# Squared signs from ScalarE in the top-k selections, one more search round in gate job 5, and weight pieces two jobs ahead

## The chip, the cores and the metric

One core of one Trainium2 chip. The metric is the device time of one execution in microseconds (us); lower is better. Three executions of the kernel before took 1292.65, 1290.57 and 1292.19 us, median 1292.19.

## The reference, cut to what matters

A trunk of two layers on 1024 tokens of width 1024, in float32. Layer 0 is latent attention, layer 1 sparse attention with a top-k index; each ends with an output projection and a gated embedding. The change lies in layer 1, from its q projection to the first attention rows:

```python
q, k, v, qi, ki, wi, z = jnp.split(h @ w_in, DSA_SPLITS, axis=-1)
score = jnp.einsum('bqhk,bqh->bqk', jax.nn.relu(logits), wi * (IDX_HEADS ** -0.5))
score = jnp.where(causal[None], score, -jnp.inf)
_, idx = lax.top_k(score, top_k)          # top_k = 256 of up to 1024 keys
...
return (o * jax.nn.silu(z)) @ w_out
```

So each query row needs the set of its 256 best keys; among equal scores the lower index wins. Rows of the first two 128-token tiles have at most 256 keys and need no selection, so six tiles (t = 2 to 7, with (t+1)*128 keys) are searched.

## The kernel before, in words

A planner, `plan()`, lists steps in one order, and each engine walks that list and issues its own part of each step, in order. So the list is the program order of every engine at once, and a step that an engine takes late holds up all that stands behind it on that engine. SyncE (SP) issues all transfers, also in list order.

**Projections of layer 1.** The input projection goes by chunks of 512 output columns: small ones, then kv, q (two chunks, `for i in (3, 4)`), z (two chunks, `z_chunk(1, 5, ...)` and `z_chunk(1, 6, ...)`). A chunk has 8 weight pieces of 128 rows (d = 0 to 7) and 8 jobs. A job is 24 matmuls: 8 pieces times 3 products (L2050, L2051, L2052) of high and low halves. TensorE writes job results in turn into the four PSUM banks of ring A (0 to 3), and a bank is free again when VectorE has read it: by the rotation for q (L1681 to L1686) and by the multiplication with the row scale for z (L1813). The sixteen gate (z) jobs of the two z chunks are called k = 0 to 15 here.

**Weight pieces.** For each piece SP issues a load into one of three slots of `raw` (L1260), GpSimd (POOL) casts it into the high half (L1398) and subtracts to get the low half (L1401). `ahead(chunk, job)` puts the pieces of the next chunk in the list: pieces 0 and 1 with job 0, piece job + 1 with each later job. The load stands on SP ahead of the same job's store, and behind the store of the job before, which waits for VectorE's rotation, or for ScalarE's Silu (L1578).

**The search.** For every row the 256th best score is found bit by bit, in 32 rounds for the six tiles together. A round is the step `bit` (ScalarE: three Sign passes with a sum over tiles 5, 6, 7, L1560; VectorE: three counting passes over tiles 2, 3, 4, L1945) and the step `bit_end` (VectorE: two small operations, L1953 and L1961, that make the next candidate, for which the next round waits on both engines). Each kv, q and z job brings a round, whose VectorE counts come before the job's own read of PSUM; one kv job and the gate jobs in `TWO_ROUNDS` bring a second. The 32nd round is that of gate job 7. Then comes `last_step` (VectorE only, L1966 to L1989), in gate job 8, which signals the thresholds (`thr`).

**The selections.** `sel` runs once per tile, in the order of `SELECT` (6, 4, 7, 3, 5, 2): five of them with gate jobs 9 to 13, the sixth (t = 2) after the first two attention rows in job 14. On VectorE: `is_equal` of score and threshold (L1999), a running sum of it by `tensor_tensor_scan` (L2000), the number still needed (`need`, L2002), and the comparison that overwrites the scores by the selection (L2004). On ScalarE: the Sign of threshold minus score into a side buffer with its sum (L1570).

**The first attention rows.** In gate job 14 TensorE does the scores S of head 0 for row tiles 6 and 7. The first, S6, takes banks 2 and 3, and needs the split of k (`split4` to kT in job 12, VectorE L1673) and the multiplication of gate job 12. The second, S7, takes banks 0 and 1 and needs the multiplication of gate job 14. VectorE reduces each (L2022), ScalarE takes Exp (L1642), POOL normalises (L1433, L1434). Gate job 15 follows on TensorE, then the rest of the attention.

Lines that the steps touch: `TWO_ROUNDS` L57, `ahead` L170, `z_chunk` L252, the q loop L819, `after_bits` L839, `z_extra` L848, ScalarE's `sel` L1563, VectorE's `sel` L1991.

Of the kernel before, what the change touches and what calls it, by code (L numbers as in the profile page):

```python
# [19 lines left out]
ALU = mybir.AluOpType  # L20
ACT = mybir.ActivationFunctionType
F32 = mybir.dt.float32
# [5 lines left out]
P = 128  # L28
# [3 lines left out]
KD = D // P  # L32
CW = 512
# [20 lines left out]
SEARCH = [2, 3, 4, 5, 6, 7]  # L54
ACT_TILES = [5, 6, 7]
KV_EARLY = 3
TWO_ROUNDS = (1, 3)  # L57
MASKS = [0, 1, 4, 5, 2, 3, 6, 7]
SELECT = [6, 4, 7, 3, 5, 2]
TWO_PI = 2 * np.pi  # L60
# [12 lines left out]
def two_pi_parts():  # L73
# [25 lines left out]
             "x2_st", "ph_ld", "st0", "st1", "cs_st", "cs_ld", "t2_ld", "k0_ld", "lat_ld", "pe_st0", "pe_st1", "pe_ld0", "pe_ld1", "qi_ld0", "qi_ld1", "out_st"])  # L99
PLAIN_SEMS = ["a_full", "b_full", "hi", "lo", "sq", "rstd", "xn", "w", "zs", "rot_in", "rot",  # L100
              "xadd", "sg", "pp", "relu", "sc", "nb", "ex", "pn", "og", "stage", "trig",
              "consts", "ones", "strip", "xsq", "xacc", "tok_ms", "tok_rs", "dg_hi", "dg_lo", "rb", "zr", "gr", "xt", "xsum", "mk", "vcopy", "found", "thr", "sgn", "widx", "w_hi", "w0", "fk", "tally", "cand", "pool_chain", "dve_chain", "fin", "k_low"]


class Step:
# [3 lines left out]
def plan():  # L109
# [57 lines left out]
            return None  # L167
        return split_at[g - RAW_SLOTS if g - RAW_SLOTS >= KD else g % RAW_SLOTS]

    def ahead(chunk, job):  # L170

        for d in ([0, 1] if job == 0 else [job + 1] if job + 1 < KD else []):
            w(chunk, d)

    def small_piece(kind, res, k, **kw):
# [23 lines left out]
    def next_chunk(lay, i):  # L199
        at = [c[:2] for c in CHUNKS].index((lay, i)) + 1  # L200
        return CHUNKS[at] if at < len(CHUNKS) else None
# [50 lines left out]
    def z_chunk(lay, i, base, prefetch=True, extra=None):  # L252
        for job in range(8):
            st = search_begin() if lay else None
            if prefetch:
                ahead(next_chunk(lay, i), job)
            slot = job % 2
            if lay == 0:
                proj(lay, i, job, ["zr"], {"zr": 1, "zs": 1, "z_st%d" % slot: 1}, slot=slot, base=base)
            else:  # L260
                proj(lay, i, job, ["zr"], {"zr": 1, "zs": 1, "z_st%d" % slot: 1}, slot=slot, base=base, rb=rows_at[job // 4],
                     side_read=now["found"], ring="B" if base and job == 7 else "A")
                gate_free[slot] = now["z_st%d" % slot]
                search_end(st)
            if extra:
                extra(8 * (base // CW) + job)
# [551 lines left out]
            search()  # L818
    for i in (3, 4):  # L819
        for t in range(T):  # L820
            ahead(next_chunk(1, i), t)
            slot = t % 2
            st = search_begin()
            rope_job(1, i, t, slot, extra_inc={"st%d" % slot: 1}, base=(i - 3) * CW, st_before=now["st%d" % slot])
            search_end(st)
# [11 lines left out]
    first_q = {}  # L837

    after_bits = [("last_step", {"thr": 1}, {})]  # L839
    after_bits += [("sel", {"found": 1, "sgn": 1}, {"t": t, "side_free": max(0, j - 1)}) for j, t in enumerate(SELECT)]  # L840
    k_ready, v_ready, early, p0_stored = {}, {}, [], []

    def v_prep(g, ld, act_free):
# [4 lines left out]
    def z_extra(k):  # L848
        if k in TWO_ROUNDS:
            search()  # L850
        if not bits and 8 <= k < 14 and after_bits:
            kind, incs, kw = after_bits.pop(0)
            add(kind, incs, **kw)
            if kw.get("t") in order[:2]:
                mask_made[kw["t"]] = add("mask_first", {"mk": 1}, t=kw["t"]).after["mk"]
        if k == 10:
            first_q["ready"], rd = q_prep(0, ld)
            first_q["v_ld"] = t2_load("v", 0, rd)
        if k == 12:
            for j in range(2):  # L860
                k_ready[0] = split4("p1", 0, ("k0_ld", k0.after["k0_ld"]), dest="kT", g=0, j=j).after["lo"]
        if k == 13:
            first_q["next"] = t2_load("q", 1, v_prep(0, first_q["v_ld"], now["a_full"]))
        if k in (9, 11, 13):
            w(chunk_of(1, 7), k // 2 - 4)
        if k == 14:
            for qb in order[:2]:
                ps = att["n"] % 3
                early.append((0, qb, e_step(s_step(1, 0, qb, max(first_q["ready"], k_ready[0]), first=True, mask=mask_made[qb])), ps))
            kind, incs, kw = after_bits.pop(0)  # L870
            add(kind, incs, **kw)
            p0_stored.extend(gate_free[j] for j in range(2))
    ld = t2_load("q", 0, ("b_full", now["b_full"]))
    k0 = add("k0_load", {"k0_ld": 1}, stored=q_stored)
    add("silu_room", {}, rot=now["rot"])
    z_chunk(1, 5, 0, extra=z_extra)
    z_chunk(1, 6, CW, prefetch=False, extra=z_extra)
    while after_bits:
        kind, incs, kw = after_bits.pop(0)
        add(kind, incs, **kw)  # L880
    read_by["G"] = ("found", now["found"])
    act_free = now["a_full"]
    ld = first_q["next"]
# [69 lines left out]
def build(nc, x_t, in_cols, p, positions, w_in0, q_norm, kv_norm, w_uq, w_uk, w_uv, w_out0, w_in1, w_out1,  # L953
# [5 lines left out]
    with ExitStack() as ctx:  # L959
# [183 lines left out]
        def gate_rows(s):  # L1143

            if s.n["lay"] == 1 and s.n["base"] and s.n["job"] == 7:
                return xr[:, 59 * P:63 * P]
            return (gz, p0)[s.n["lay"]][:, s.n["slot"] * CW:(s.n["slot"] + 1) * CW]

        def side_at(t):

            at = 51 * P if t >= 5 else 59 * P
            return xr[:, at:at + (t + 1) * P]

        def score_at(t, c0=0, n=None):
            n = (t + 1) * P - c0 if n is None else n
            return xr[:, SCORE_AT[t] + c0:SCORE_AT[t] + c0 + n]
# [303 lines left out]
        def _(act_e):  # L1460
# [4 lines left out]
            for s in steps:  # L1465
# [86 lines left out]
                elif k == "bit":  # L1552
# [3 lines left out]
                    for t in ACT_TILES:  # L1556
                        i = SEARCH.index(t)
                        if s.before["tally"] or t != ACT_TILES[0]:
# [1 line left out]
                        nc.scalar.activation(bank(6, (t + 1) * P), score_at(t), ACT.Sign,  # L1560
                                             bias=u_cand.bitcast(F32)[:, i:i + 1], scale=-1.0,
                                             accum_out=cnt[:, i:i + 1]).then_inc(sem["tally"], 1)
                elif k == "sel":  # L1563

                    t = n["t"]
                    i = SEARCH.index(t)
# [1 line left out]
                    if n["side_free"]:  # L1568
                        act_e.wait_ge(sem["found"], n["side_free"])
                    nc.scalar.activation(side_at(t), score_at(t), ACT.Sign, bias=u_cand.bitcast(F32)[:, i:i + 1],  # L1570
                                         scale=-1.0, accum_out=cnt[:, i:i + 1]).then_inc(sem["sgn"], 1)
                elif k == "proj":
                    name, b = n["name"], s.banks[0]
                    if name == "z":
# [87 lines left out]
        def _(dve):  # L1662
            chain = [0]

            def linked(ins):

                chain[0] += 1
                ins.then_inc(sem["dve_chain"], 1)
                dve.wait_ge(sem["dve_chain"], chain[0])
# [32 lines left out]
            for s in steps:  # L1702
# [288 lines left out]
                elif k == "sel":  # L1991

                    t = n["t"]
                    i, keys = SEARCH.index(t), (t + 1) * P
                    thr = u_cand.bitcast(F32)[:, i:i + 1]
                    eq, order = gz[:, 0:keys], (gz[:, CW:CW + keys] if t == FULL else cs[:, 0:keys])
                    if s.before["found"]:
                        dve.wait_ge(sem["found"], s.before["found"])
                    linked(nc.vector.tensor_scalar(eq, score_at(t), thr, None, ALU.is_equal))  # L1999
                    linked(nc.vector.tensor_tensor_scan(order, eq, eq, float(2 * keys - 4 * TOPK), ALU.add, ALU.add))  # L2000
                    dve.wait_ge(sem["sgn"], s.after["sgn"])
                    linked(nc.vector.scalar_tensor_tensor(need[:, i:i + 1], order[:, keys - 1:keys], 0.5, cnt[:, i:i + 1],  # L2002
                                                          ALU.mult, ALU.add))
                    nc.vector.scalar_tensor_tensor(score_at(t), order, need[:, i:i + 1], side_at(t), ALU.is_le,  # L2004
                                                   ALU.is_gt).then_inc(sem["found"], 1)
                elif k == "S":
                    ps, keys = n["ps"], (n["qb"] + 1) * P
# [324 lines left out]
```

## Time and profile before

| | |
|---|---|
| median of three runs | 1292.19 us (1290.57 to 1292.65) |
| the profiled execution | 1293.26 us |
| its span, first to last instruction | 1291.5 us |
| mean granted clock of TensorE | 0.998 |
| q chunks on VectorE (rotations) | 755 to 840 us |
| gate jobs with search rounds on VectorE | 840 to 881 us |
| last step and selections | 881 to 924 us |

Times within the span are us from its start. A timeline row gives start, duration, engine, line, operation, output and input; a bracket behind it gives the idle time of that engine just before and what ended it. Matmuls overlap each other, so a row of 0.39 us stands for a step of about 0.23 us.

### The profile page before, as it was taken

The page shows a single profiled execution, that of the slowest core. Times are in us where ns is not written, and L with a number is a line of the kernel's source. Part 1 is how long each engine was busy: PE and PEld are TensorE (multiplying, and loading weights), DVE is VectorE, ACT ScalarE, POOL GpSimd, SP SyncE. Part 2 cuts the span into 40 slices and gives each one's busy share as a digit, 9 for nine tenths or more (in the row PEclk, how much of TensorE's full clock was granted, in tenths as well). Part 3 has the DMA queues.
Part 4 walks back from the last instruction along what each step waited for, and adds up shares of the span by engine and source line. Part 5 has one row for each costly group of instructions (what it writes and reads, how often), then busy time and mean ns, then how long its engine had stood idle before and what let it go on. Part 6 is the DMA issues. An engine that isn't in the chain of part 4 may idle for free.

```text
span 1291.5 us, 19427 instructions
## 1 busy us (share of the span) xinstructions
PE 1269.8 (98%) x6746; PEld 1089.2 (84%) x6746; DVE 814.7 (63%) x1587; ACT 594.9 (46%) x1173; POOL 509.6 (39%) x690
## 2 busy tenths in 40 slices
PE   9999999999999999999999999999899999999997
PEld 8888889999998888888888887887789998888885
DVE  7444545555556736546888789989878776344233
ACT  8422145454454214213355566684666664134222
POOL 1631044554546633333410523232566657432200
PEclk9999999999999999999999999999999999999999
DMA  6232432121112432322321323243222212431123
GB/s 211 76 114 82 123 114 67 49 74 50 57 33 66 131 98 82 98 72 80 110 67 42 98 85 104 89 128 99 92 82 83 74 43 73 139 106 41 50 65 90
DMA packets 94640, 111.16 MB, mean 86 GB/s; under 512 B 10193, under 2 KB 56529, under 8 KB 94545
## 3 DMA queue, kind: packets, MB, share of 16 engines
q1 hardware_dynamic: 94544, 109.92, 27.6%
q8 instruction: 57, 0.93, 0.3%
q14 instruction: 39, 0.31, 0.1%
HBM read 78.96 MB, written 27.79 MB: 83 GB/s over the span
## 4 chain that ended last, share of the span: by engine, by line
PE 79%; DVE 13%; ACT 5%; issue 2%; POOL 0%; DVEq 0%; POOLq 0%; ACTq 0%
PE psum L2050 22%; PE psum L2051 22%; PE psum L2052 22%; PE psum L2288 5%; ACT psum L1560 4%; DVE gz L1945 3%; PE psum L2272 3%; DVE act_lo L1673 2%; PE psum L2256 2%; DVE p L1681 1%; DVE psum L1682 1%; PE psum L2114 1%; DVE bits_u L1961 1%; DVE cs L2000 1%; DVE bits_u L1953 1%
## 5 line engine op out<-in xcount | busy, mean ns | idle before, releaser
L2050 PE MATMUL psum<-act_hi,ring_lo 128*128 128x512 f32 x640 | 251.6, 393 | 2.6 <-POOL ring_lo L1401 1.6
L2052 PE MATMUL psum<-act_hi,ring_hi 128*128 128x512 f32 x640 | 249.3, 390 | 0.0
L2051 PE MATMUL psum<-act_lo,ring_hi 128*128 128x512 f32 x640 | 249.2, 389 | 0.0
L1398 POOL CAST ring_hi<-raw 128x512 fp32r<-128x512 f32 x120 | 81.6, 680 | 347.6 <-DMA raw<-in_dsa_w_in 176.5
L2050 PE MATMUL psum<-ring_hi,act_lo 128*128 128x512 f32 x432 | 170.0, 394 | 2.2 <-POOL ring_lo L1401 2.2
L2051 PE MATMUL psum<-ring_lo,act_hi 128*128 128x512 f32 x432 | 169.0, 391 | 0.0
L2052 PE MATMUL psum<-ring_hi,act_hi 128*128 128x512 f32 x432 | 168.9, 391 | 0.0
L1401 POOL TENSOR_TENSOR ring_lo<-raw,ring_hi 128x512 fp32r<-128x512 f32 x120 | 161.8, 1348 | 9.7
L1673 DVE TENSOR_TENSOR act_lo<-psum,act_hi 128x512 fp32r<-128x512 f32 (+2 forms) x228 | 124.9, 574 | 57.6 <-ACT act_hi L1463 31.2
L2050 PEld LDWEIGHTS psum<-act_hi,ring_lo 128*128 128x128 f32 x640 | 120.2, 188 | 28.5 <-POOL ring_lo L1401 2.1
L2052 PEld LDWEIGHTS psum<-act_hi,ring_hi 128*128 128x128 f32 x640 | 120.2, 188 | 25.5
L2051 PEld LDWEIGHTS psum<-act_lo,ring_hi 128*128 128x128 f32 x640 | 120.3, 188 | 24.1
L1433 POOL TENSOR_TENSOR small<-small 128x1 f32<-128x1 f32 x128 | 70.5, 551 | 157.7 <-ACT p L1642 105.6
L2050 PE MATMUL psum<-act_hi,act_lo 128*128 128x256 f32 (+3 forms) x416 | 126.0, 303 | 0.6 <-DVE act_lo L1673 0.4
L1463 ACT ACTIVATE act_hi<-psum 128x512 fp32r<-128x512 f32 (+1 forms) x196 | 88.8, 491 | 79.0 <-PE psum L2288 78.4
L2051 PE MATMUL psum<-act_lo,act_hi 128*128 128x256 f32 (+3 forms) x416 | 122.9, 295 | 0.0
L2052 PE MATMUL psum<-act_hi 128*128 128x256 f32 (+3 forms) x416 | 122.5, 295 | 0.0
L1560 ACT ACTIVATE psum<-xr,bits_u 128x768 f32<-128x768 f32 (+2 forms) x96 | 97.2, 1013 | 52.4 <-DVE bits_u L1961 41.7
L2050 PEld LDWEIGHTS psum<-ring_hi,act_lo 128*128 128x128 f32 x432 | 81.7, 189 | 19.4 <-POOL ring_lo L1401 2.6
L2052 PEld LDWEIGHTS psum<-ring_hi,act_hi 128*128 128x128 f32 x432 | 81.6, 189 | 17.3
L2051 PEld LDWEIGHTS psum<-ring_lo,act_hi 128*128 128x128 f32 x432 | 81.7, 189 | 16.5
L1642 ACT ACTIVATE p<-p,small 128x896 f32<-128x896 f32 (+7 forms) x86 | 67.1, 780 | 42.3 <-DVE small L2014 31.7
(313 smaller groups left out, 2554.4 us busy)
## 6 DMA issues: line engine op xcount, KB each, us to landing
raw<-in_dsa_w_in SPq DMA_DIRECT2D x48, 256.0 KB, 3.1
gz<-z_scratch SPq DMA_DIRECT2D x16, 512.0 KB, 3.4
raw<-in_ple_w_gate SPq DMA_DIRECT2D x32, 256.0 KB, 3.1
raw<-in_mla_w_in SPq DMA_DIRECT2D x19, 256.0 KB, 3.0
xr<-in_x_t SPq DMA_DIRECT2D x16, 256.0 KB, 6.1
z_scratch<-gz SPq DMA_DIRECT2D x16, 256.0 KB, 2.1
raw<-in_mla_w_out SPq DMA_DIRECT2D x16, 256.0 KB, 3.0
p<-in_x_t SPq DMA_DIRECT2D x16, 256.0 KB, 3.0
```

Source lines behind the costliest of these rows:

```text
L1398: last = nc.gpsimd.tensor_copy(dst, src[:, c0:c0 + cols])
L1401: last = nc.gpsimd.tensor_tensor(dst, src[:, c0:c0 + cols], hi.bitcast(F32), ALU.subtract)
L1433: linked(nc.gpsimd.tensor_tensor(one_over, sm[:, n["ps"]:n["ps"] + 1], minus_one, ALU.pow))
L1463: nc.scalar.activation(dst, src, ACT.Copy).then_inc(sem["hi"], 1)
L1560: nc.scalar.activation(bank(6, (t + 1) * P), score_at(t), ACT.Sign, bias=u_cand.bitcast(F32)[:, i:i + 1], scale=-1.0, accum_out=cnt[:, i:i ...
L1642: nc.scalar.activation(rows[ps][:, 0:keys], rows[ps][:, 0:keys], ACT.Exp, bias=nb[:, ps:ps + 1], scale=-1.0, accum_out=sm[:, ps:ps + 1]).t ...
L1673: nc.vector.tensor_tensor(dst, src, hi.bitcast(F32), ALU.subtract).then_inc(sem["lo"], 1)
L1945: linked(nc.vector.tensor_scalar(gz[:, 0:(t + 1) * P], score_at(t), cand[:, i:i + 1], 0.0, ALU.is_lt, ALU.add, accum_out=cnt[:, i:i + 1]))
L2050: nc.tensor.matmul(dst, lhs(1), rhs(0), start=start, stop=False)
L2051: nc.tensor.matmul(dst, lhs(0), rhs(1), start=False, stop=False)
L2052: return nc.tensor.matmul(dst, lhs(0), rhs(0), start=False, stop=stop)
L2288: last = nc.tensor.transpose(bank(b)[:, i * P:(i + 1) * P], rows[n["ps"]][:, c:c + P], ident[:])
```

## The change

The search gets a second round in gate job 5, so that the last round is that of job 6, `last_step` goes to job 7 and the six selections to jobs 8 to 13. The selection is split in two steps: `sel_signs` (ScalarE: Sign with sum as before, then Square of the signs into the buffer that the scan uses) is listed one gate job ahead of `sel` (VectorE: scan in place, `need`, comparison). The square is 0 where score and threshold are equal and 1 elsewhere, so the scan adds it to a running sum and adds a broadcast -1, and `is_equal` is gone. In layer 1's two q chunks and its first z chunk, pieces 0, 1, 2 come with job 0 and piece job + 2 with each later one.

```diff
-TWO_ROUNDS = (1, 3)
+TWO_ROUNDS = (1, 3, 5)
...
-    def ahead(chunk, job):
-        for d in ([0, 1] if job == 0 else [job + 1] if job + 1 < KD else []):
+    def ahead(chunk, job, lead=1):
+        for d in (range(lead + 1) if job == 0 else [job + lead] if job + lead < KD else []):
             w(chunk, d)
...
-                ahead(next_chunk(lay, i), job)
+                ahead(next_chunk(lay, i), job, 1 + lay)
...
-            ahead(next_chunk(1, i), t)
+            ahead(next_chunk(1, i), t, 2)
...
-    after_bits += [("sel", {"found": 1, "sgn": 1}, {"t": t, "side_free": max(0, j - 1)}) for j, t in enumerate(SELECT)]
+    after_bits += [("sel", {"found": 1}, {"t": t}) for t in SELECT]
+    signed = []
+    def sel_signs():
+        j = len(signed)
+        if j < len(SELECT):
+            signed.append(add("sel_signs", {"sgn": 1, "apart": 1}, t=SELECT[j], side_free=max(0, j - 1)).after["apart"])
...
-        if not bits and 8 <= k < 14 and after_bits:
+        if not bits and 7 <= k < 14 and after_bits:
             kind, incs, kw = after_bits.pop(0)
+            if kind == "sel":
+                kw["apart"] = signed[SELECT.index(kw["t"])]
             add(kind, incs, **kw)
+            sel_signs()
...
-            kind, incs, kw = after_bits.pop(0)
-            add(kind, incs, **kw)
             p0_stored.extend(gate_free[j] for j in range(2))
...
+        def order_at(t):
+            return (cs if t >= 5 else gz)[:, 0:(t + 1) * P]
...
+                    act_e.wait_ge(sem["sgn"], s.after["sgn"])
+                    nc.scalar.activation(order_at(t), side_at(t), ACT.Square).then_inc(sem["apart"], 1)
...
-                    linked(nc.vector.tensor_scalar(eq, score_at(t), thr, None, ALU.is_equal))
-                    linked(nc.vector.tensor_tensor_scan(order, eq, eq, float(2 * keys - 4 * TOPK), ALU.add, ALU.add))
-                    dve.wait_ge(sem["sgn"], s.after["sgn"])
-                    linked(nc.vector.scalar_tensor_tensor(need[:, i:i + 1], order[:, keys - 1:keys], 0.5, cnt[:, i:i + 1],
-                                                          ALU.mult, ALU.add))
-                    nc.vector.scalar_tensor_tensor(score_at(t), order, need[:, i:i + 1], side_at(t), ALU.is_le,
+                    order = order_at(t)
+                    dve.wait_ge(sem["apart"], n["apart"])
+                    linked(nc.vector.tensor_tensor_scan(order, order, minus_one.to_broadcast([P, keys]), float(2 * TOPK - keys),
+                                                        ALU.add, ALU.add))
+                    linked(nc.vector.scalar_tensor_tensor(need[:, i:i + 1], cnt[:, i:i + 1], order[:, keys - 1:keys],
+                                                          minus_half[:, 0:1], ALU.subtract, ALU.mult))
+                    nc.vector.scalar_tensor_tensor(score_at(t), order, need[:, i:i + 1], side_at(t), ALU.is_ge,
                                                    ALU.is_gt).then_inc(sem["found"], 1)
```

## Rows read from the trace of the kernel before

**Rows 1.** Timeline of TensorE: its three longest idles between 700 and 925 us.

```profile
789.51 0.50 PE L2050 MATMUL psum<-ring_hi,act_lo 128*128 128x512 f32 x1 [2.19 <-POOL ring_lo L1401]
...
878.49 0.50 PE L2050 MATMUL psum<-act_hi,ring_lo 128*128 128x512 f32 x1 [1.64 <-POOL ring_lo L1401]
...
916.92 0.47 PE L2050 MATMUL psum<-act_hi,kpe_lo 128*128 128x512 f32 x1 [1.80 <-DVE p L1813]
```

**Rows 2.** Three stages: us, busy (count) PE, PEld, DVE, ACT, POOL; clock, DMA.

```profile
755.00:840.00 85.00, 82.81 (x366) 68.25 (x365) 81.10 (x210) 54.86 (x99) 30.40 (x32) 1.00 0.32 98
840.00:881.00 41.00, 39.36 (x174) 32.27 (x173) 34.12 (x92) 36.63 (x65) 15.10 (x16) 1.00 0.38 123
881.00:917.00 36.00, 34.20 (x161) 28.32 (x159) 34.72 (x57) 11.80 (x23) 7.87 (x6) 1.00 0.24 81
```

**Rows 3.** Chain that ended last, 700 to 960 us: shares by line.

```profile
by line: ACT psum L1560 19.1%; DVE gz L1945 14.2%; issue 7.5%; DVE p L1681 5.1%; DVE psum L1682 4.5%; PE psum L2050 4.1%; PE psum L2052 4.0%; PE psum L2051 4.0%; DVE bits_u L1961 3.7%; DVE cs L2000 3.6%; DVE bits_u L1953 3.2%; DVE p L1685 3
```

**Rows 4.** The same chain, 872 to 930 us: start, us, what.

```profile
881.24 0.69 DVE p L1813
...
888.58 0.69 DVE p L1813
...
916.09 0.70 DVE p L1813
```

**Rows 5.** Timeline, second z chunk: SP's last two loads, POOL's last subtraction.

```profile
869.67 0.43 SPq L1260 DMA_DIRECT2D raw<-in_dsa_w_in  x1
...
873.58 0.43 SPq L1260 DMA_DIRECT2D raw<-in_dsa_w_in  x1
...
877.16 1.27 POOL L1401 TENSOR_TENSOR ring_lo<-raw,ring_hi 128x512 fp32r<-128x512 f32 x1
```

**Rows 6.** Timeline of VectorE: rotation of the first q chunk's last job.

```profile
792.57 0.69 DVE L1681 TENSOR_TENSOR p<-psum,cs 128x512 f32<-128x512 f32 x1
```

**Rows 7.** Timeline of ScalarE: first Sign of gate jobs 5 and 6.

```profile
869.19 0.91 ACT L1560 ACTIVATE psum<-xr,bits_u 128x768 f32<-128x768 f32 x1
...
873.09 0.91 ACT L1560 ACTIVATE psum<-xr,bits_u 128x768 f32<-128x768 f32 x1
```

**Rows 8.** Windows of VectorE by line, 881 to 917: L1999, then L2000.

```profile
881.00:917.00 36.00, 3.80 (x5) 1.00 0.24 81
...
881.00:917.00 36.00, 9.36 (x5) 1.00 0.24 81
```

**Rows 9.** ScalarE: first selection's Sign and sum; Square of 1024.

```profile
889.84 1.03 ACT L1570 ACTIVATE xr<-xr,bits_u 128x896 f32<-128x896 f32 x1
890.78 0.19 ACT L1570 ACTIVATION_READ_ACCUMULATOR xr<-xr,bits_u 128x1 f32 x1
...
L1470 ACT ACTIVATE p<-xr x8: 1056/1061/1061, 1235.6 to 1284.5; 128x1024 f32<-128x1024 f32 x8
```

**Rows 10.** Timeline of VectorE: the sixth selection's scan and comparison; gate job 15.

```profile
920.19 0.96 DVE L2000 TENSOR_TENSOR_SCAN gz<-gz 128x384 f32<-128x384 f32 x1
...
922.98 0.62 DVE L2004 SCALAR_TENSOR_TENSOR xr<-gz,small,xr 128x384 f32<-128x384 f32 x1
924.04 0.69 DVE L1813 TENSOR_TENSOR xr<-psum,z_row 128x512 f32<-128x512 f32 x1 [0.45 <-PE psum L2052]
```

**Rows 11.** Timeline: `need` of two selections on VectorE, POOL's subtraction beside the second.

```profile
891.96 0.16 DVE L2002 SCALAR_TENSOR_TENSOR small<-cs,small 128x1 f32<-128x1 f32 x1
...
895.24 2.35 POOL L1401 TENSOR_TENSOR ring_lo<-raw,ring_hi 128x512 fp32r<-128x512 f32 x1
...
896.53 1.07 DVE L2002 SCALAR_TENSOR_TENSOR small<-cs,small 128x1 f32<-128x1 f32 x1
```

**Rows 12.** VectorE line L1953, all 32 rounds: ns min/median/max, first and last start.

```profile
L1953 DVE TENSOR_TENSOR bits_u<-small x32: 156/166/1202, 723.4 to 880.8; 128x6 uint32<-128x6 f32 x32
```

**Rows 13.** Windows at the kernel's end, columns as in rows 2.

```profile
1282.90:1284.00 1.10, 0.00 (x0) 0.00 (x0) 0.96 (x2) 0.00 (x0) 0.00 (x0) 1.00 0.74 223
...
1287.00:1288.00 1.00, 0.00 (x0) 0.00 (x0) 0.83 (x1) 0.00 (x0) 0.00 (x0) 0.66 0.00 0
```

More of the change, by code:

```diff
@@ L101 @@
               "xadd", "sg", "pp", "relu", "sc", "nb", "ex", "pn", "og", "stage", "trig",
-              "consts", "ones", "strip", "xsq", "xacc", "tok_ms", "tok_rs", "dg_hi", "dg_lo", "rb", "zr", "gr", "xt", "xsum", "mk", "vcopy", "found", "thr", "sgn", "widx", "w_hi", "w0", "fk", "tally", "cand", "pool_chain", "dve_chain", "fin", "k_low"]
+              "consts", "ones", "strip", "xsq", "xacc", "tok_ms", "tok_rs", "dg_hi", "dg_lo", "rb", "zr", "gr", "xt", "xsum", "mk", "apart", "vcopy", "found", "thr", "sgn", "widx", "w_hi", "w0", "fk", "tally", "cand", "pool_chain", "dve_chain", "fin", "k_low"]
 class Step:
@@ L877, in plan @@
     z_chunk(1, 6, CW, prefetch=False, extra=z_extra)
-    while after_bits:
-        kind, incs, kw = after_bits.pop(0)
-        add(kind, incs, **kw)
+    assert not after_bits
     read_by["G"] = ("found", now["found"])
@@ L1562, in _ @@
                                              accum_out=cnt[:, i:i + 1]).then_inc(sem["tally"], 1)
-                elif k == "sel":
+                elif k == "sel_signs":
                     t = n["t"]
@@ L1994, in _ @@
                     i, keys = SEARCH.index(t), (t + 1) * P
[L1995 to L1998, printed above, removed]
-                    linked(nc.vector.tensor_scalar(eq, score_at(t), thr, None, ALU.is_equal))
-                    linked(nc.vector.tensor_tensor_scan(order, eq, eq, float(2 * keys - 4 * TOPK), ALU.add, ALU.add))
-                    dve.wait_ge(sem["sgn"], s.after["sgn"])
-                    linked(nc.vector.scalar_tensor_tensor(need[:, i:i + 1], order[:, keys - 1:keys], 0.5, cnt[:, i:i + 1],
-                                                          ALU.mult, ALU.add))
-                    nc.vector.scalar_tensor_tensor(score_at(t), order, need[:, i:i + 1], side_at(t), ALU.is_le,
+                    order = order_at(t)
[5 more added lines that the diff above has]
+                    nc.vector.scalar_tensor_tensor(score_at(t), order, need[:, i:i + 1], side_at(t), ALU.is_ge,
                                                    ALU.is_gt).then_inc(sem["found"], 1)
```

## Prediction

> **What bounds the kernel now.** I read the timeline of TensorE first, since the change aims at its waits. Between 700 and 925 us it stands idle three times for more than 0.5 us: 2.19 us before a matmul of the second q chunk and 1.64 us before one of the second z chunk, both for the low half of a weight piece, and 1.80 us before S7, for a gate multiplication on VectorE [rows 1]. Together 5.63 us, which is all that TensorE could win here. The windows by stage then show that VectorE is as full as TensorE where the q chunks are read (81.10 of 85 us) and from the last step to S7 (34.72 of 36), and that ScalarE is the fullest of the helpers while the gate jobs carry search rounds (36.63 of 41) [rows 2]. TensorE's own figure (82.81 of 85) doesn't say which of the two leads, because it works ahead through four banks.
>
> The chain of waits decides it. From 700 to 960 us its largest lines are ScalarE's Sign passes and VectorE's counts, each several times a matmul line [rows 3]; it runs through the search, the last step (between the gate multiplications at 881.24 and 888.58) and the selections to the multiplication of gate job 14 at 916.09, and only there into TensorE, at S7 [rows 1, 4]. So up to 917 us TensorE is ahead and waits at the end, and time is won only where the chain of search and selections gets shorter.
>
> **The change, part by part.** The durations are those of the profiled execution, which took 1293.26 us, 1.07 above the median of 1292.19; I put the difference on the median.
>
> *Weight pieces two jobs ahead.* A job is 24 matmuls at 82.81/366 = 0.226 us, 5.43 us [rows 2]. In the q chunk TensorE went on as soon as the low half was there, at 789.5 [rows 1]; listed one job earlier, the piece is there some 5 us before, and the 2.19 us wait goes. In the z chunk the last piece takes the place of the sixth counted from 0 on SP, whose load was issued at 869.67; from load to the end of the subtraction the last one took 877.16 + 1.27 - 873.58 = 4.85 us [rows 5], so it is ready at 874.5. TensorE, 2.19 us earlier, wants it at 878.49 - 1.64 - 2.19 = 874.7. That wait goes too, or leaves some tenths. What is late next? Not VectorE's work: TensorE had finished the first q chunk's last job at about 782.6 (the wait began at 787.3, 21 matmuls into the next job), and its rotation began at 792.57 [rows 6], 10 us later. VectorE takes no work earlier when TensorE is quicker. So these 3.83 us put TensorE further ahead, and I count them as nothing at the end: the cover is the chain. If the chain weren't the bound, they would be worth 3.83. SP's queue moves with the third load of job 0, which stands ahead of that job's store, and in the z chunk with one that may wait for its slot. The stores have two buffers and nobody reads them before the attention, so I put 0 for that; a store that came late enough to hold VectorE would cost one load, 0.43 [rows 5].
>
> *One more round in gate job 5.* The rounds stay 32. With a gate job's Silu between them they follow each other in 873.09 - 869.19 = 3.90 us on ScalarE [rows 7], and TensorE had finished those gate jobs long before (VectorE's 10 us). A round moved between jobs is the same round; "one job sooner" in the list is not sooner in time. I take 0, with what clashes can do below.
>
> *One gate multiplication more on the chain.* Before, gate job 8's multiplication at 881.24 came ahead of the last step; now job 7's does, and jobs 8 to 14 instead of 9 to 14 lie between threshold and S7: +0.69 [rows 4].
>
> *Selections.* Five `is_equal` on the chain go: -3.80 [rows 8]. The first square has no job's time to hide in: threshold just before 888.58, Sign 890.78 - 889.84 = 0.94 to its sum, sum 0.19, Square of 896 about 1.06 x 896/1024 = 0.93, and three handovers of some 0.05, so the scan can start at 890.8 [rows 9]. VectorE has a multiplication of 0.69 for that time and then stands still for 1.55: +1.55. The other five squares are listed a job ahead, a VectorE job here takes (916.09 - 888.58)/5 = 5.5 us [rows 4], and ScalarE has 24 of 36 us free [rows 2], so they are hidden. The sixth selection was hidden behind gate job 15 on TensorE, whose multiplication waited for TensorE all the same; now it comes before S7: scan 0.96, `need` 0.16, comparison 0.62, +1.74 [rows 10, 11]. The sum: 0.69 + 1.55 + 1.74 - 3.80 = **+0.18**. After S7 VectorE has nothing of the sixth selection left, which frees some tenths in the first normalisations; I take -0.3 there, bounded by 0 and -1.0.
>
> *Clashes with POOL.* `need` takes 0.16 us alone and 1.07 while POOL subtracts [rows 11]; the small operation at the round's end takes 0.17 in the median and up to 1.20 [rows 12]. The loads of two pieces (gate jobs 9 and 11) now follow one selection later, so I expect two caught `need` again: 0. If none is caught -1.8, if four are, +1.8. In the search the pieces move against 26 rounds; I bound that by two of the longest clashes, 2 x 1.03 = 2.1, either way. The Trainium skill, "SBUF — State Buffer" (Who interferes with whom), calls this an exclusive lock that a VectorE operation with two SBUF inputs and a POOL operation that reads SBUF hold for the whole instruction. The new scan still has two inputs, though one is a single column; by that rule it clashes as before and my sum stands, and without the rule I would take some tenths off.
>
> In all 0.18 - 0.3, some -0.1 to -0.2: 1292.0 us. About 0.2% (2.6 us) is what a measurement can tell from no change.
>
> **The rivals.**
> *TensorE is the bound after all.* For it: its busy share, and that its waits name exactly what the change mends [rows 1, 2]. Then all three go, -5.63: 1286.6 us. Against it: S7 needs gate job 14's multiplication, and my count puts that at 916.09 + 0.18. Chance 0.12.
> *The scan gets quicker.* All six scans come to 9.36 + 0.96 = 10.32 us [rows 8, 10], 2.2 ns an element; with one real input instead of two they might take half, -5.2: 1287.0. Against it: nothing in the trace shows such a scan, and the running sum depends on each element before. Chance 0.06. "DVE: opcode table, instruction layouts, handler registers and perf-mode slots" in the Trainium skill (Datapath and trigger behaviour) says that the built-in scan runs at half throughput because its result is fed back to an earlier stage; by that rule another operand changes nothing and this rival falls; no row here shows a scan with one.
> *TensorE's clock falls in the wait before S7.* The three waits become two that lie close together. S6 ended at 916.92 - 1.80 = 915.1 and takes some 1.4, so gate job 14 would end near 913.7 - 3.8 = 909.9. S6 then waits for the low halves of kT, which on VectorE now stand ahead of job 13's multiplication, the sixth selection and the split of v: no later than 916.3 - 0.7 - 1.7 = 913.9, a microsecond sooner with v's split. S7 waits until 916.9. That makes some 3 and 2.5 us, with S6 between. In this trace the granted clock was 1.00 over every wait up to 2.19 us, but after the last matmul (ended by 1282.9) it fell between 1287 and 1288, 4 to 5 us later [rows 13]. If it falls here to 1.2 GHz, the 6 matmuls of S7 and 24 of gate job 15 cost up to 30 x 0.226 = 6.8 us more; half of that, 3.4, gives 1295.4. It decides if TensorE stays idle as long as at the kernel's end, which needs S6 late as well. Chance 0.10. "TensorE: Matmul & The Clock Gate" in the Trainium skill (Why this matters for your kernels) warns of idle gaps between bursts of matmuls for this reason; by it this rival stands, and only rows can tell whether the gaps here are long enough.
>
> **How the numbers follow.** The forecast has 0.72. Within it, clashes (2.1 and 1.8, rarely together) reach past 2.6 us in perhaps 6 of 72 cases, faster and slower alike. Faster by over 0.2%: 0.12 + 0.06 + 0.03 = 0.21; slower: 0.10 + 0.03 = 0.13; within: 0.66. The forecast's own range is 1289.5 to 1294.6. For 8 in 10 the range goes down to the quicker scan, 1287.0, and up to the middle of the clock's case, 1295.4; the first rival and the upper half of the third are left out, 0.17.
>
> **What would show it.** Right: no wait for POOL's subtraction on TensorE near 787 and 875 us; L1999 gone; last step at the same time as before, within 1 us; VectorE idle some 1.5 us before the first scan; gate job 14's multiplication near 916; TensorE idle 5 us or more before S6 and S7 together, for VectorE's lines L1673 and L1813. Wrong: that multiplication more than 2.6 us from 916.09 with clashes alike, a last step that follows the list and comes 3 us or more sooner, scans of another length, or a granted clock under 1.00 near 917.

## The result, and the profile after

The changed kernel is slower: median 1296.24 us (1293.69 to 1297.28, six executions) beside 1292.58 us for the kernel before, ratio 1.0026, 95% interval 1.0017 to 1.0036. Measured a second time, in other rounds, it took 1294.45 us beside 1292.27, ratio 1.0031 (1.0021 to 1.0041). The ratios, here and below, compare with the kernel before in the same rounds; they are not the quotients of the two medians, which would be 1.0028 and 1.0017 here. The forecast was 1292.0 us, most likely no difference. The profiled execution took 1296.56 us, its span is 1294.7 us.

The timeline of TensorE in the changed kernel, its waits of over 1 us between 840 and 925 us:

```profile
876.16 0.50 PE L2057 MATMUL psum<-act_hi,ring_lo 128*128 128x512 f32 x1 [1.21 <-POOL ring_lo L1409]
...
914.11 0.50 PE L2057 MATMUL psum<-act_hi,kpe_lo 128*128 128x512 f32 x1 [2.54 <-DVE act_lo L1683]
...
918.31 0.76 PE L2057 MATMUL psum<-act_hi,kpe_lo 128*128 128x512 f32 x1 [2.00 <-DVE p L1823]
```

Before, TensorE waited 2.19 and 1.64 us for POOL and 1.80 us ahead of S7 [rows 1]. The first wait for a piece is gone and the second is shorter; what TensorE saved there it now waits ahead of S6 (2.54) and S7 (2.00). The windows of the changed kernel around them (us, busy time with count of PE, PEld, DVE, ACT, POOL, then the granted clock, DMA share, GB/s) show what came with it:

```profile
913.00:914.00 1.00, 0.00 (x0) 0.00 (x0) 1.00 (x3) 0.00 (x0) 0.98 (x1) 1.00 0.00 0
914.00:915.00 1.00, 0.89 (x3) 0.77 (x4) 1.00 (x3) 0.32 (x1) 0.00 (x0) 0.81 0.00 0
915.00:916.00 1.00, 1.00 (x4) 0.70 (x3) 0.93 (x3) 1.00 (x2) 0.00 (x0) 0.50 0.00 0
...
921.00:922.00 1.00, 1.00 (x5) 0.81 (x4) 0.76 (x1) 0.27 (x2) 0.00 (x0) 0.78 1.02 383
922.00:923.00 1.00, 1.00 (x6) 0.83 (x5) 0.47 (x2) 0.49 (x1) 0.34 (x1) 1.00 0.25 94
```

The clock fell from 1.00 (2.4 GHz) to 0.50 (1.2 GHz) while S6 ran, stayed there over the second wait and S7, and was back at 922. In the kernel before it was 1.00 in the whole stage, its wait ahead of S7 included [rows 2], and on to 940 us. The chain of waits of the changed kernel has the price in it, matmul by matmul:

```profile
890.02 1.15 ACT xr L1578 x2
...
917.47 0.70 DVE p L1823
918.31 0.76 PE psum L2057
919.07 0.43 PE psum L2058
...
921.20 0.40 PE psum L2057
921.60 0.23 PE psum L2058
...
926.89 0.70 DVE xr L1823
```

A matmul of the chain takes 0.43 us until 921.2 and 0.23 behind it. The chain also leaves the search later: ScalarE's first Sign and the multiplication behind the threshold both start at 890.02, the multiplication before at 888.58 [rows 4].

Four marks split the span. They are on VectorE: the multiplication that follows the threshold, gate job 14's multiplication (which releases S7), and the first output of the attention (the first multiplication with z); the last is the end of the span.

| profiled execution | threshold | gate job 14 | first output | end |
|---|---|---|---|---|
| before | 888.58 | 916.09 | 934.66 | 1291.5 |
| changed | 890.02 | 917.47 | 937.48 | 1294.7 |
| difference of the step | +1.44 | -0.06 | +1.44 | +0.38 |

The rows of the first output on VectorE, before and changed:

```profile
934.66 0.42 DVE L2035 TENSOR_TENSOR xr<-psum,gz 128x256 f32<-128x256 f32 x1 [0.89 <-PE psum L2052]
...
937.48 0.42 DVE L2042 TENSOR_TENSOR xr<-psum,gz 128x256 f32<-128x256 f32 x1 [0.87 <-PE psum L2059]
```

The last row of the table is the growth of each stretch: 27.45 us instead of 27.51 from threshold to gate job 14, 20.01 instead of 18.57 from there to the first output. Together 3.20, the difference of the spans. So the selections, on which the forecast's sum was spent, came out even. The time went at two places that the sum had at nothing: the search before (scatter, as the table of all executions shows further down), and TensorE behind S7.

### The profile page after: what moved, and what is told of

Read it like the earlier page. It is cut to its first block, busy times and chain, and to the rows that moved or that the text cites. A ratio compares the mean times of both kernels' runs of the same rounds, so it can differ in the third digit from the quotient of the medians.

```text
span 1294.7 us, 19421 instructions
## 1 busy us (share of the span) xinstructions
PE 1271.8 (98%) x6746; PEld 1090.6 (84%) x6746; DVE 809.7 (63%) x1581; ACT 599.7 (46%) x1179; POOL 508.6 (39%) x690
## 4 chain that ended last, share of the span: by engine, by line
PE 79%; DVE 13%; ACT 5%; issue 2%; DMA 0%; POOL 0%; SPq 0%; DVEq 0%; POOLq 0%; ACTq 0%
PE psum L2057 22%; PE psum L2058 22%; PE psum L2059 22%; PE psum L2295 5%; ACT psum L1568 4%; DVE gz L1955 3%; PE psum L2279 3%; DVE act_lo L1683 2%; PE psum L2263 2%; DVE p L1691 1%; DVE psum L1692 1%; PE psum L2121 1%; DVE bits_u L1963 1%; DVE p L1695 1%; DVE bits_u L1971 1%
```

## The experiments

The theory after the result: TensorE's clock falls in the two waits, and that is the loss; the later threshold is either the earlier weight pieces' doing or scatter. Its rivals: the new selections or the extra round cost the time, and the clock falls where TensorE waits anyway; or the pieces slow the search.

**Small matmuls in the waits.** The changed kernel, ahead of S6 and S7 on TensorE:

```diff
...
+if n["first"]:
+    pe.wait_ge(sem["lo"], n["warm"])
+    for _ in range(20):
+        nc.tensor.matmul(bank(7, P), ones_r[:], ones_r[:], start=True, stop=True)
```

> The changed kernel with 20 small matmuls (128x128, results never read) ahead of each of S6 and S7 on TensorE, which give it something to do in its two waits. Theory A (the clock that falls to 1.2 GHz in these waits costs about 1.5 to 2.3 us, the later end of the search the rest): the granted clock stays 1.00 from 911 to 925 us, gate job 15's multiplication comes 1.4 us or more sooner than 926.89, S7 still waits for the multiplication near 917.5, and the time falls from 1296.2 to between 1293.9 and 1294.9 us. Rival B (the loss lies in search and selections alone, TensorE's clock falls where it waits anyway): clock 1.00, time within 0.5 us of 1296.2.

Measured: 1293.15 us (1292.05 to 1294.79), ratio to the kernel before 1.0009 (1.0000 to 1.0017). That is 0.75 us under theory A's range and far from rival B's. The mean granted clock was 0.997 or 0.998 in all eleven executions; in the changed kernel's fifteen (both measurements) it was 0.993 to 0.996 in thirteen and 0.997 in two, and these two were the fastest of their rounds (1293.69 and 1294.10). Two windows of this run, in S6 and in S7, show the clock at 1.00 (as do all from 905 to 940 us):

```profile
912.00:913.00 1.00, 0.84 (x4) 0.72 (x5) 1.00 (x3) 0.27 (x1) 0.00 (x0) 1.00 0.00 0
...
917.00:918.00 1.00, 1.00 (x6) 0.83 (x5) 0.21 (x2) 1.00 (x1) 0.00 (x0) 1.00 0.77 202
```

Timeline of VectorE, with the idle time before each row:

```profile
915.52 0.68 DVE L1823 TENSOR_TENSOR p<-psum,z_row 128x512 f32<-128x512 f32 x1
...
923.47 0.69 DVE L1823 TENSOR_TENSOR xr<-psum,z_row 128x512 f32<-128x512 f32 x1 [4.23 <-PE psum L2059]
```

From gate job 14's to gate job 15's multiplication it is 7.95 us here and 926.89 - 917.47 = 9.42 in the changed kernel; the kernel before had 924.04 - 916.09 = 7.95 [rows 4, 10]. S7 waited for the multiplication as before and the work is the same, so the 1.47 us are the clock's. Rival B falls.

**Pieces one job ahead again.** The changed kernel with

```diff
-ahead(next_chunk(lay, i), job, 1 + lay)
+ahead(next_chunk(lay, i), job)
...
-ahead(next_chunk(1, i), t, 2)
+ahead(next_chunk(1, i), t)
```

> The changed kernel with the weight pieces one job ahead again, as before; selections and search as changed. Theory A with the pieces as the cause of the later search: TensorE waits for POOL again near 787 and 877 us (2.2 and 1.6 us), the last step is back at 882 to 888.6, the waits before S6 and S7 are under 2 us together, the clock stays 1.00, and the time is that of the kernel before within 1 us, 1291.8 to 1293.2. Rival B (the new selections or the extra round cost the time, whatever the pieces do): 1295 to 1296.5. Rival C (the pieces only cost the clock, and the search ends late because of the extra round): last step ends near 890, clock 1.00, 1294 to 1294.6.

Measured: 1292.59 us, ratio 1.0001 (0.9992 to 1.0010). Of the timeline of TensorE:

```profile
788.58 0.50 PE L2057 MATMUL psum<-ring_hi,act_lo 128*128 128x512 f32 x1 [1.78 <-POOL ring_lo L1409]
...
876.72 0.50 PE L2057 MATMUL psum<-act_hi,ring_lo 128*128 128x512 f32 x1 [0.76 <-POOL ring_lo L1409]
...
914.90 0.47 PE L2057 MATMUL psum<-act_hi,kpe_lo 128*128 128x512 f32 x1 [1.56 <-DVE p L1823]
```

The waits for POOL are back, if shorter than before, S6 does not wait, and the clock is 1.00 from 755 to 940 us; in S7:

```profile
915.00:916.00 1.00, 1.00 (x5) 0.82 (x6) 0.76 (x2) 0.98 (x2) 0.00 (x0) 1.00 0.47 124
```

New selections and extra round cost nothing that can be measured: rival B falls again, and rival C with it (threshold at 886.80, earlier than before).

**The pieces alone.** The kernel before with only the longer lead, and then the same with 36 small matmuls ahead of S7.

```diff
-def ahead(chunk, job):
-    for d in ([0, 1] if job == 0 else [job + 1] if job + 1 < KD else []):
+def ahead(chunk, job, lead=1):
+    for d in (range(lead + 1) if job == 0 else [job + lead] if job + lead < KD else []):
...
+if n["first"] and qb == 7:
+    for _ in range(36):
+        nc.tensor.matmul(bank(7, P), ones_r[:], ones_r[:], start=True, stop=True)
```

> The kernel before with only the weight pieces two jobs ahead. Theory A: TensorE's 3.8 us come together before S7 with what it waited there already, in all about 5 us, the granted clock falls below 1.00 near 915 us and the time is 1294 to 1296 us. Rival D (the clock falls only together with the new selections, which make S6 late as well): one wait of 4 to 5.6 us before S7, clock 1.00, 1292 to 1293 us. Rival E (TensorE was the bound after all): 1287 to 1289 us.

> The kernel before with the weight pieces two jobs ahead, and 36 small matmuls (results never read) ahead of S7, which take about 3.8 of the 4.5 us that TensorE waited there. Theory A: the clock stays 1.00 and the time is back at the kernel before, 1291.6 to 1292.8 us; so the lead by itself costs and gives nothing but the clock. Rival I (the earlier pieces slow the search): clock 1.00, last step later than 888.5, 1293.5 us or more. Rival E (TensorE was the bound): under 1290 us.

Measured: 1294.07 us without the small matmuls, ratio 1.0008 (0.9999 to 1.0018); 1292.40 us with them, 0.9997 (0.9987 to 1.0008). Timeline of TensorE and windows of the first of the two:

```profile
910.02 0.50 PE L2050 MATMUL psum<-act_hi,kpe_lo 128*128 128x512 f32 x1 [0.16 <-DVE act_lo L1673]
...
916.01 0.77 PE L2050 MATMUL psum<-act_hi,kpe_lo 128*128 128x512 f32 x1 [4.50 <-DVE p L1813]
```

```profile
913.00:914.00 1.00, 0.00 (x0) 0.00 (x0) 0.96 (x2) 0.09 (x1) 0.00 (x0) 1.00 0.00 0
914.00:915.00 1.00, 0.00 (x0) 0.00 (x0) 1.00 (x2) 0.00 (x0) 0.00 (x0) 0.66 0.00 0
915.00:916.00 1.00, 0.00 (x0) 0.02 (x1) 1.00 (x3) 0.10 (x1) 0.00 (x0) 0.50 0.00 0
```

Here S6 is on time, one wait of 4.50 us stands ahead of S7, and the clock falls inside it. Gate job 14's multiplication came at 915.18, 0.91 sooner than before, and yet the first output at 936.13 and not 934.66: 20.95 us between them instead of 18.57. With the small matmuls these are 18.54 us again and the clock is 1.00. In S7 of that run:

```profile
918.00:919.00 1.00, 1.00 (x6) 0.84 (x5) 0.27 (x3) 1.00 (x1) 0.00 (x0) 1.00 0.85 234
```

So by itself the lead gives nothing, and in the profile it costs the clock. Rivals D and E fall, and rival I by the median (the profiled execution of the second run would have fitted it: 1293.56 us, threshold at 888.91, which is within the scatter shown below). The intervals of the two ratios overlap from 0.9999 to 1.0008 and both hold 1: the times alone don't tell the two runs apart, the traces do.

**Two selections behind S7.** If the path from the threshold is what S7 waits for, it should be shortened. Tiles 3 and 2 go behind S7, tile 2 with buffers of its own:

```diff
-SELECT = [6, 4, 7, 3, 5, 2]
+SELECT = [6, 4, 7, 5, 3, 2]
...
-        if not bits and 7 <= k < 14 and after_bits:
+        if not bits and k in (7, 8, 9, 10, 12):
...
         if k == 14:
...
+            while after_bits:
+                kind, incs, kw = after_bits.pop(0)
+                add(kind, incs, apart=signed[SELECT.index(kw["t"])], **kw)
...
```

> The changed kernel with the selections of tiles 3 and 2 moved behind S7 and gate job 14 (order 6, 4, 7, 5, then 3 and 2; their signs are still listed ahead, tile 2 in side and sum buffers of its own). Theory A: the path from threshold to S7 loses two scans, needs and comparisons (1.21 + 0.22 + 0.75 and 0.94 + 0.22 + 0.62, in all 3.96 us); gate job 14's multiplication comes near 913.5, TensorE waits under 1.5 us before S6 and S7 together, the clock stays 1.00; the two selections fit into VectorE's idle time behind S7 (2.07 and 4.42 us in the changed kernel), gate job 15's multiplication comes near 921, and the time is 1288.5 to 1291 us. Rival F (what is moved comes back behind S7, where VectorE then ends last): gate job 15's multiplication not before 923.5, 1292 to 1294 us.

Measured: 1293.83 us, ratio 1.0012 (1.0003 to 1.0020): a miss for theory A, inside rival F's range. Of the timelines of VectorE and TensorE in this run:

```profile
911.46 1.23 DVE L2057 TENSOR_TENSOR act_lo<-t,act_hi 128x1024 fp32r<-128x1024 f32 x1 [2.80 <-ACT act_hi L1675]
912.61 0.68 DVE L1831 TENSOR_TENSOR p<-psum,z_row 128x512 f32<-128x512 f32 x1
...
913.44 0.47 PE L2065 MATMUL psum<-act_hi,kpe_lo 128*128 128x512 f32 x1 [3.48 <-DVE p L1831]
...
918.84 1.87 DVE L2019 SCALAR_TENSOR_TENSOR xr<-gz,small,xr 128x512 f32<-128x512 f32 x1
...
923.25 0.69 DVE L1831 TENSOR_TENSOR xr<-psum,z_row 128x512 f32<-128x512 f32 x1 [0.20 <-DVE xr L2019]
```

The multiplication came at 912.61, 0.9 us sooner than worked out, but S6 was early too, so S7 waited 3.48 us, and the granted clock was 0.50 from 914 to 917. What came late next was the split of v: VectorE reached it 2.80 us before ScalarE had its high half, and the multiplication stood behind it. Rival F is not refuted here: gate job 15's multiplication came at 923.25, right behind the last moved comparison, and the moved comparison of 512 took 1.87 us (0.75 in the changed kernel). How much of the miss is the clock's and how much the moved work's was not separated.

**The split of v behind S7 too.**

```diff
-first_q["next"] = t2_load("q", 1, v_prep(0, first_q["v_ld"], now["a_full"]))
+first_q["read"] = now["a_full"]
...
                 add(kind, incs, apart=signed[SELECT.index(kw["t"])], **kw)
+            first_q["next"] = t2_load("q", 1, v_prep(0, first_q["v_ld"], first_q["read"]))
```

> The run with tiles 3 and 2 behind S7, and now the split of v moved behind S7 and those two selections as well: in that run VectorE stood still 2.80 us for it, ahead of gate job 14's multiplication, and S7 waited 3.48 us for that. Theory A: the multiplication comes at 908.7 to 910 us, TensorE waits under 1.5 us before S6 and S7 together, clock 1.00, gate job 15's multiplication near 918, 1287 to 1289.5 us. Rival F (what is moved comes back behind S7): gate job 15's multiplication at 922 or later, or the later attention rows wait for v or the selections; 1291 to 1293.5 us.

Measured: **1289.97 us, ratio 0.9986 (0.9977 to 0.9995)**, faster than both kernels. Timeline of VectorE, then of TensorE:

```profile
909.42 0.69 DVE L1832 TENSOR_TENSOR p<-psum,z_row 128x512 f32<-128x512 f32 x1 [0.20 <-PE psum L2068]
...
919.86 0.68 DVE L1832 TENSOR_TENSOR xr<-psum,z_row 128x512 f32<-128x512 f32 x1
...
920.98 1.09 PE L2304 MATMUL psum<-ident,cs 128*128 128x128 f32 x8 [1.45 <-POOL cs L1451]
...
923.61 1.09 PE L2130 MATMUL psum<-ident,t 128*128 128x128 f32 x8 [1.54 <-DMA t<-q_scratch]
```

Now the multiplication waits 0.20 us for TensorE, not the other way round; S6 and S7 follow gate job 14 with no wait of 0.3 us, and the clock is 1.00 from 905 to 940. The time is 0.5 us above the expected range: behind S7 some of it comes back. Gate job 15's multiplication came at 919.86 (near 918 was expected), right behind the split of v on VectorE, and TensorE waits for POOL's normalisation and for the next head's q, whose load stands behind the split of v. The same kernel with the pieces one job ahead:

> The same, but the weight pieces one job ahead, as in the kernel before. Theory A (the two-job lead is worth something once VectorE is no longer what S7 waits for): TensorE's two waits for POOL (about 2.2 and 1.6 us) now reach the end of the kernel, 1.5 to 3.8 us slower than with the lead, 1289 to 1292.5 us. Rival H (VectorE still bounds): within 0.7 us of the run with the lead.

Measured: 1292.36 us, ratio 1.0003 (0.9994 to 1.0011), as theory A had it. In its timeline of VectorE, gate job 14's multiplication waits 3.40 us for TensorE:

```profile
912.47 0.69 DVE L1832 TENSOR_TENSOR p<-psum,z_row 128x512 f32<-128x512 f32 x1 [3.40 <-PE psum L2068]
```

With thresholds 0.14 us apart (887.07 and 887.21) it comes 3.05 us later than with the lead. So the lead is worth 2.4 us in the medians (each interval is some 1.2 us to either side) once VectorE is no longer last, and nothing while it is. In the profile without the lead the clock fell too, to 0.55 in the window 928 to 931, but that is behind the multiplication, so none of the 3.05 us is the clock's; from there to the first output the two profiles differ by 0.16 us (21.19 and 21.03), and what the fall cost inside that step was not separated. One more step, with the split of v between the two selections, and the faster version again beside it:

> The faster version (tiles 3 and 2 and the split of v behind S7) with the split of v between the two selections instead of behind both. There TensorE waited 1.54 us for the load of the next head's q, which is issued behind the split of v at 919.97. Theory A: the load is issued some 2.3 us sooner (one selection: 0.95 + 0.70 + 0.62), that wait goes, and the time falls by 0.5 to 1.5 us against the faster version in the same rounds, to 1288.5 to 1289.7 us. Rival J (the tables for the next row tiles, which need all six selections, now come later by the 1.22 us of the split and take the gain back): within 0.5 us of it.

> The faster version once more, in the same rounds: 1289.3 to 1290.7 us, ratio to the kernel before under 1.

Measured: 1290.03 us (0.9985, 0.9976 to 0.9994) and 1290.47 us (0.9988, 0.9979 to 0.9997). The wait for q is gone, but POOL's normalisation still ends late and a split on VectorE takes the place of the load; timeline of TensorE in the first of the two:

```profile
921.40 1.09 PE L2305 MATMUL psum<-ident,cs 128*128 128x128 f32 x8 [1.36 <-POOL cs L1452]
923.27 1.09 PE L2131 MATMUL psum<-ident,t 128*128 128x128 f32 x8 [0.78 <-DVE act_lo L1693]
```

The time is over theory A's range, and the 0.44 us between the two runs lie within rival J's 0.5, and within the noise. Rival J's reason, that the tables for the next row tiles come late, is not shown by these rows.

**The changed kernel once more.**

> The changed kernel again, in the rounds of the three below. Theory A: its clock falls near 914 us in most executions, mean granted clock 0.994 to 0.996 in those, and the median is 1295 to 1296.5 us; executions whose mean clock is 0.997 or more take 1292.5 to 1294. Rival G (the first measurement owed part of its time to that chip or to the search of those executions): median within 0.6 us of 1293.15, the time with small matmuls in the waits.

Measured: 1294.45 us (1294.10 to 1297.24), ratio 1.0031 (1.0021 to 1.0041). A little under theory A's range, and over rival G's. Timeline of TensorE:

```profile
911.97 0.50 PE L2057 MATMUL psum<-act_hi,kpe_lo 128*128 128x512 f32 x1 [1.80 <-DVE act_lo L1683]
...
916.17 0.76 PE L2057 MATMUL psum<-act_hi,kpe_lo 128*128 128x512 f32 x1 [2.10 <-DVE p L1823]
```

The clock fell in S6 again (0.80 in the window 912 to 913, 0.50 to 919). The marks of all profiled executions, worked out as above:

| profiled execution | threshold at | to gate job 14 | to first output | to the end |
|---|---|---|---|---|
| before | 888.58 | 27.51 | 18.57 | 356.84 |
| changed | 890.02 | 27.45 | 20.01 | 357.22 |
| changed, again | 888.10 | 27.24 | 20.07 | 357.19 |
| changed, small matmuls | 886.97 | 28.55 | 18.67 | 357.21 |
| changed, lead one | 886.80 | 27.26 | 18.53 | 357.21 |
| before, lead two | 887.65 | 27.53 | 20.95 | 356.77 |
| before, lead two, small matmuls | 888.91 | 27.52 | 18.54 | 356.73 |
| two selections behind S7 | 886.67 | 25.94 | 21.23 | 357.16 |
| two selections and v behind S7 | 887.21 | 22.21 | 21.03 | 357.15 |
| the same, again | 887.28 | 22.30 | 21.07 | 357.15 |
| the same, lead one | 887.07 | 25.40 | 21.19 | 357.14 |
| the same, v between | 887.38 | 22.17 | 21.60 | 357.15 |

The third step has three values with a reason: about 18.6 with the clock held, 20.0 to 20.95 where it fell, and 21.0 to 21.6 where two selections stand in it (with a fall of the clock as well in the profiles of 25.94 and 25.40). The threshold scatters by more than the lead does: with the new search and lead two it came between 886.67 and 890.02, with lead one at 886.80 and 887.07. The first profile of the changed kernel is the latest of them, and its +1.44 arises in the last eight rounds of the search. The ends of rounds 24 and 32 on VectorE, changed, then changed again:

```profile
846.61 0.17 DVE L1963 TENSOR_TENSOR bits_u<-small 128x6 uint32<-128x6 f32 x1 [1.64 <-ACT psum L1568]
...
882.28 0.17 DVE L1963 TENSOR_TENSOR bits_u<-small 128x6 uint32<-128x6 f32 x1 [0.44 <-ACT psum L1568]
```

```profile
846.14 0.20 DVE L1963 TENSOR_TENSOR bits_u<-small 128x6 uint32<-128x6 f32 x1 [1.64 <-ACT psum L1568]
...
880.37 0.17 DVE L1963 TENSOR_TENSOR bits_u<-small 128x6 uint32<-128x6 f32 x1 [0.44 <-ACT psum L1568]
```

These rounds took 35.67 us in the one and 34.23 in the other execution of the same kernel, and 34.32 in the kernel before (846.52 to 880.84). So the +1.44 is scatter between executions, within the 2.1 us that the prediction allowed for clashes in the search, and not the pieces. (The 28.55 us of the run with small matmuls hold a clash of its own, a comparison of 768 that took 2.13 us.)

## Why the prediction was wrong, step by step

*What bounds.* Right: VectorE and ScalarE from the search to S7, TensorE ahead. The kernel before with the longer lead and the clock held measures 0.9997, and in its profile the waits for pieces were 1.35 us instead of 3.83, so some 2.5 us fewer are worth nothing there. TensorE as the bound, at 0.12, falls. Of the two waits the first went in every profile with the longer lead; the second, which was to go or leave some tenths, left 1.21 and under 0.3 us in the two profiles of the changed kernel, 0.40 and 1.35 in the two of the pieces alone.

*The sum from the threshold to S7.* Right: +0.18 forecast, -0.06 and -0.27 in the two profiles of the changed kernel; a clash moved the same step to +1.04 in the run with small matmuls. Timeline of VectorE and POOL in the first:

```profile
892.17 2.02 DVE L2007 TENSOR_TENSOR_SCAN cs<-cs,small 128x896 f32<-128x896 f32 x1 [1.46 <-ACT cs L1581]
894.24 0.22 DVE L2009 SCALAR_TENSOR_TENSOR small<-small,cs 128x1 f32<-128x1 f32 x1
...
899.71 2.28 DVE L2007 TENSOR_TENSOR_SCAN cs<-cs,small 128x1024 f32<-128x1024 f32 x1
...
900.06 2.33 POOL L1406 CAST ring_hi<-raw 128x512 fp32r<-128x512 f32 x1 [3.39 <-DMA raw<-in_dsa_w_out]
...
902.44 2.42 DVE L2011 SCALAR_TENSOR_TENSOR xr<-cs,small,xr 128x1024 f32<-128x1024 f32 x1
...
902.48 1.30 POOL L1409 TENSOR_TENSOR ring_lo<-raw,ring_hi 128x512 fp32r<-128x512 f32 x1
```

The stall for the first square is 1.46 (forecast 1.55). The scan of 896 takes 2.02 us with one column as its second input, as it did with two full ones in the runs with the old selections, and those of 1024 and 768 agree within 0.02; only the scan of 512 differs, 1.51 before, beside POOL, and 1.21 now. (The prediction's 2.2 ns an element holds for the longest scans; its 10.32 us over 4224 elements are 2.4.) The quicker scan, at 0.06, falls, and the rule of the Trainium skill that was weighed against it ("DVE: opcode table, instruction layouts, handler registers and perf-mode slots", Datapath and trigger behaviour) agrees with the trace.

*Clashes.* The size was right, the victim not. No `need` was caught for long (0.22 to 0.38 us); the comparisons of 1024 and 768 were, with 2.42 and 1.46 us, where the same comparisons take 1.29 and 1.02 without a clash in the run of the pieces alone. That is 1.57 us for two clashes, beside 1.82 for the two caught `need` that the forecast kept. The comparison reads two inputs from SBUF, as in the rule of the Trainium skill that the prediction cites ("SBUF — State Buffer", Who interferes with whom), and the trace agrees that such a pair clashes. But it began 0.04 us ahead of POOL's subtraction (902.44 and 902.48), and yet it is the one that was held, while the subtraction took its usual 1.30. The new scan clashes as well, as the prediction took it by that rule: POOL's cast beside the scan of 1024 took 2.33 us, another one 0.61.

*The tenths behind S7.* Wrong, but small: with the clock held the step to the first output is 18.53 (lead one) and 18.67 (small matmuls) beside 18.57 before, not 0.3 less. VectorE waits for TensorE there (4.23 us ahead of gate job 15's multiplication with the clock held), so freeing it gave nothing.

*The step that failed.* It is the third rival, the clock, and in it the sentence "It decides if TensorE stays idle as long as at the kernel's end, which needs S6 late as well", with its chance of 0.10. The two waits were forecast nearly to size ("some 3 and 2.5 us"; measured 2.54 and 2.00). But the clock was judged by one pair of rows from the kernel's end, where it fell 4 to 5 us after the last matmul [rows 13], and by waits up to 2.19 us over which it had held. The runs show that it does not need that much: it fell in S6 behind a wait of 1.80 us, in S7 behind one of 3.48, and, with S6 on time, inside the wait of 4.50, within 3.5 us of the last matmul. What TensorE's spare time does once it is all in one place had to be asked of the forecast's own case, not of a rival's; and the range ended at the middle of this rival's case, 1295.4, under the 1296.24 measured first; the second measurement, 1294.45, lies inside it. The Trainium skill, "TensorE: Matmul & The Clock Gate" (Why this matters for your kernels), warns of idle gaps between bursts; here the warning was the thing that counted, and the traces agree: the clock fell in all four profiles with waits of 3.48 us or more ahead of S6 and S7 together.

*Its price.* Mis-sized on the other side. The 6.8 us at most and "half of that, 3.4" charged S7 and gate job 15; the clock was back by 922, after some seven of their thirty matmuls, and the profiles show 1.44 and 1.50 us for the changed kernel, 2.38 for the pieces alone. By the ratios it is more for the changed kernel: from 1.0026 or 1.0031 down to 1.0009 with the clock held, 2.2 or 2.8 us, where each interval is some 1.2 us to either side. By the medians, each against the kernel before in its rounds, it is 2.7 or 1.2 us. So the size is known no better than 1.2 to 2.8 us.

*What is left open.* With the clock held the changed kernel stands at 1.0009 (1.0000 to 1.0017). Some 0.4 us of it are in the last column of the table, in every profile with the new selections, and they lie at one place: VectorE's wait for the last matmuls of the kernel. Before, then changed again:

```profile
1283.00 0.69 DVE L1891 TENSOR_TENSOR p<-psum,p 128x512 f32<-128x512 f32 x1 [1.83 <-PE psum L2052]
```

```profile
1284.14 0.69 DVE L1901 TENSOR_TENSOR p<-psum,p 128x512 f32<-128x512 f32 x1 [2.19 <-PE psum L2059]
```

This wait is 1.82 or 1.83 us in the three profiles with the old selections and 2.18 to 2.20 in the nine with the new ones, though the last matmul itself starts as long after the first output (347.85 and 347.86 us in these two). Why the result is read later stays open. The rest of the 1.0009 can't be told from nothing.

## What to carry to other kernels

A wait that is taken from an engine that isn't the bound does not vanish: it gathers where that engine next meets the bound, and on TensorE gaps gathered in one place can cost more than the same gaps spread out, because its clock fell there. So an earlier transfer goes together with a shorter path at the place where its time will gather: the same lead that cost the changed kernel its clock (1.44 and 1.50 us in its profiles) was worth 2.4 us in the medians with two selections and a split moved behind S7. And when work is moved off such a path, the next thing in program order (here the split of v) has to be looked at as well.

## What the runs showed of the hardware that was not expected

A wait of 1.80 us ahead of S7 left the clock at 1.00 in the kernel before; a wait of 1.80 us ahead of S6 in the second profile of the changed kernel was followed by 0.50 within the first microsecond of matmuls. In the run with lead one and the split behind S7 it fell to 0.50 behind waits of 1.02 and 1.88 us (between 921 and 926 us), and with lead two it stayed at 1.00 over waits of 1.45 and 1.54 at the same place. The length of one wait alone doesn't tell which; what does stays open. Small matmuls whose results nobody reads held the clock at 1.00 both times they were tried.

From the first output on, all twelve profiles ran in step: the 31st output came 141.66 to 141.73 us after the first in each. What differs in the span is decided before 938 us, and in VectorE's last wait for TensorE.
